# A diffusion layer on eight cores: adaLN by rows, an earlier gate chain, and the head norm's work dealt out anew

## What was changed

The adaLN product is turned round. Before, blocks of w_ada were the stationary operand and the two columns of silu(c) were streamed; now silu(c) is stationary and 512 columns of w_ada are streamed. ACT copies the two rows that result into `modrow` (two buffers in SBUF, each of two rows in one that was there already), and PE transposes them into columns. PE's product alternates between two banks, and the transposes between two others. The constant with identity and masks goes ahead of w_ada in SyncE's queue, the fourteen other constants go to a queue of ACT, and VectorE waits for them after the adaLN columns, not ahead of them.

In the groups, a block's gates are now computed at the end of the block before, and the sums, exponents and weights that follow from them in the first group of the block itself, where all stood at the end of the block before.

In the loop, VectorE no longer subtracts the mean and multiplies by the gate. It writes minus mean times reciprocal deviation into `nmh` (128 x 8, new), ACT normalises h with four scaled and biased copies, and GpSimd multiplies by the gate where it multiplied by the reciprocal deviation. The orders of the loop's lists on ACT and VectorE change with it: the reciprocal deviation stands ahead of the second half of `h2T_ev`, and `z_sum` ahead of `den`. `B_FIRST` holds the first group of each block; the new semaphores, `s_adaps`, `s_modrow` and `s_hsh`, count the adaLN products, the rows copied and the shifts written.

```diff
...
 B_LAST = [max(n for n in range(NG) if BLOCK_OF[n] == b) for b in range(NB)]
+B_FIRST = [min(n for n in range(NG) if BLOCK_OF[n] == b) for b in range(NB)]
 B_NT = [sum(GT[n] for n in range(NG) if BLOCK_OF[n] == b) for b in range(NB)]
...
     rden = sb("rden", [128, 2, 8])
+    nmh = sb("nmh", [128, 8])
     st1 = sb("st1", [128, 2, 6])
...
         sp.dma_start(out=b_adaT[:], in_=b_ada_d).then_inc(s_cT, 16)
+        sp.dma_start(out=cst[:], in_=cst_d).then_inc(s_cst, 16)
         for blk in range(4):
             sp.dma_start(out=wa[blk], in_=w_ada_d[:, blk * 512:(blk + 1) * 512].rearrange("(k p) n -> p k n", p=128)).then_inc(s_wa[blk], 16)
-        sp.dma_start(out=cst[:], in_=cst_d).then_inc(s_cst, 16)
-        for dst, src in ((flags, flags_d), (bsT, bsT_d), (qkw, qkw_d), (qkb, qkb_d),
-                         (fcw, fcw_d), (fcb, fcb_d), (cwk, cw_d), (xe, xe_d), (ef, ef_d), (gbo, gbo_d.partition_broadcast(128)),
-                         (gbs, gb_d.rearrange("a b -> (a b)").partition_broadcast(128)),
-                         (lng, lng_d.partition_broadcast(128)), (mngT, mngT_d), (ln1c, ln1c_d)):
-            sp.dma_start(out=dst[:], in_=src).then_inc(s_consts, 16)
         def load_group(n):
...
             if i >= 2:
-                sp.wait_ge(s_hn, i - 1)
+                sp.wait_ge(s_y, i - 1)
             sp.dma_start(out=og_in[i % 2], in_=og_d[i]).then_inc(s_ogin[i % 2], 16)
...
         pe.wait_ge(s_siluc, 1)
-        for blk in range(4):
-            b = blk % 2
-            pe.wait_ge(s_wa[blk], 16)
+
+        def ada_T(blk):
+
+            pe.wait_ge(s_modrow, blk + 1)
+            if blk == 0:
+                pe.wait_ge(s_cst, 16)
             if blk >= 2:
...
             for j in range(4):
-                for k in range(8):
-                    mm = pe.matmul(PB[2 + b][:, j * 2:j * 2 + 2], lhsT=wa[blk][:, k, j * 128:(j + 1) * 128], rhs=siluc[:, k, :], start=(k == 0), stop=(k == 7))
+                mm = pe.transpose(PB[2 + blk % 2][:, j * 2:j * 2 + 2], modrow[blk % 2][0:2, j * 128:(j + 1) * 128], ident[0:2, 0:2])
             mm.then_inc(s_adat, 1)
+
+        for blk in range(4):
+            pe.wait_ge(s_wa[blk], 16)
+            if blk >= 2:
+                pe.wait_ge(s_modrow, blk - 1)
+            for k in range(8):
+                mm = pe.matmul(PB[blk % 2][0:2, :], lhsT=siluc[:, k, :], rhs=wa[blk][:, k, :], start=(k == 0), stop=(k == 7))
+            mm.then_inc(s_adaps, 1)
+            if blk:
+                ada_T(blk - 1)
+        ada_T(3)
...
         slot_gates(0)
-        slot_sums(0)
         for n in range(NG):
...
                     v_mm(n, h)
+                if h == 1 and n in B_FIRST:
+                    slot_sums(BLOCK_OF[n])
                 if n and 2 * h < GT[n - 1]:
                     k_T(n - 1, h)
-                if h == 1 and n in B_LAST and n < NG - 1:
+                if h == 3 and n in B_LAST and n < NG - 1:
                     slot_gates(BLOCK_OF[n] + 1)
...
                     state_mm(n - 1)
-            if n in B_LAST and n < NG - 1:
-                slot_sums(BLOCK_OF[n] + 1)
         gate_sums(0, NT, 8)
...
         act.activation(out=siluc[:], in_=cT[:], func=AF.Sigmoid).then_inc(s_sig, 1)
+        for dst, src in ((flags, flags_d), (bsT, bsT_d), (qkw, qkw_d), (qkb, qkb_d),
+                         (fcw, fcw_d), (fcb, fcb_d), (cwk, cw_d), (xe, xe_d), (ef, ef_d), (gbo, gbo_d.partition_broadcast(128)),
+                         (gbs, gb_d.rearrange("a b -> (a b)").partition_broadcast(128)),
+                         (lng, lng_d.partition_broadcast(128)), (mngT, mngT_d), (ln1c, ln1c_d)):
+            act.dma_start(out=dst[:], in_=src).then_inc(s_consts, 16)
+        for blk in range(4):
+            act.wait_ge(s_adaps, blk + 1)
+            if blk >= 2:
+                act.wait_ge(s_adat, blk - 1)
+            act.activation(out=modrow[blk % 2], in_=PB[blk % 2][0:2, :], func=AF.Copy).then_inc(s_modrow, 1)
         act.wait_ge(s_consts, 16 * 14)
...
                 k_silu(n, h)
-                if h == 2 and n in B_LAST and n < NG - 1:
-                    slot_gates(BLOCK_OF[n] + 1)
+                if h == 2 and n in B_FIRST:
+                    slot_weights(BLOCK_OF[n])
                 if h == 2 and n == NG - 1:
...
             if n in B_LAST and n < NG - 1:
-                slot_weights(BLOCK_OF[n] + 1)
+                slot_gates(BLOCK_OF[n] + 1)
         own_exps()
...
+        def h_norm(c):
+            act.wait_ge(s_hsh, c + 1)
+            for h in range(4):
+                n, t = 4 * (c % 2) + h, Hq[c % 2][:, h * 128:(h + 1) * 128]
+                ins = act.activation(out=t, in_=t, func=AF.Identity, bias=nmh[:, n:n + 1], scale=rstd[:, n:n + 1])
+            ins.then_inc(s_hn, 1)
+
         def z_norm(c):
...
         for p in range(NT + 4):
+            if 0 <= p - 1 < NT:
+                h_norm(p - 1)
             if 0 <= p - 2 < NT:
...
                 z_norm(p - 3)
+            if p < NT:
+                h_rstd(p)
             if 0 <= p - 4 < NT:
                 h2T_ev(p - 4, 1)
-            if p < NT:
-                h_rstd(p)
...
         dve.tensor_copy(out=cstb[:], in_=cst[:]).then_inc(s_cstb, 1)
-        dve.wait_ge(s_consts, 16 * 14)
         for blk in range(4):
...
+        dve.wait_ge(s_consts, 16 * 14)
         for lo, hi, vec in ((0, 2, 1), (2, 6, 0)):
...
         slot_gates(0)
-        slot_totals(0)
-        slot_exponent(0)
         for n in range(NG):
...
                     k_weight(n - 1, h)
-                if h == 2 and n in B_LAST and n < NG - 1:
-                    slot_gates(BLOCK_OF[n] + 1)
+                if h == 0 and n in B_FIRST:
+                    slot_totals(BLOCK_OF[n])
+                if h == 1 and n in B_FIRST:
+                    slot_exponent(BLOCK_OF[n])
                 if h == 2 and n == NG - 1:
                     own_gates()
-                if h == 3 and n in B_LAST and n < NG - 1:
-                    slot_totals(BLOCK_OF[n] + 1)
             if n in B_LAST and n < NG - 1:
-                slot_exponent(BLOCK_OF[n] + 1)
+                slot_gates(BLOCK_OF[n] + 1)
         own_chunk_sums()
...
-        def h_center(c):
-
-            dve.wait_ge(s_hmv, c + 1)
-            dve.wait_ge(s_ogin[c % 2], 16 * (c // 2 + 1))
-            for h in range(4):
-                t = Hq[c % 2][:, h * 128:(h + 1) * 128]
-                ins = dve.scalar_tensor_tensor(out=t, in0=t, scalar=mv[:, 4 * (c % 2) + h, 0:1], in1=og_in[c % 2][:, h * 128:(h + 1) * 128], op0=ALU.subtract, op1=ALU.mult)
-            ins.then_inc(s_hn, 1)
+        def h_shift(c):
+            dve.wait_ge(s_hrs, c + 1)
+            if c >= 2:
+                dve.wait_ge(s_hn, c - 1)
+            n = 4 * (c % 2)
+            dve.scalar_tensor_tensor(out=nmh[:, n:n + 4], in0=mv[:, n:n + 4, 0], scalar=-1.0, in1=rstd[:, n:n + 4], op0=ALU.mult, op1=ALU.mult).then_inc(s_hsh, 1)
...
         for p in range(NT + 4):
-            if 0 <= p - 1 < NT:
-                h_center(p - 1)
+            if 0 <= p - 3 < NT:
+                z_sum(p - 3)
             if p < NT:
...
             if 0 <= p - 3 < NT:
-                z_sum(p - 3)
                 z_stats(p - 3)
...
                 masks(p + 1)
+            if p < NT:
+                h_shift(p)
...
-        def scale_h(c):
+        def gate_h(c):
             pool.wait_ge(s_hn, c + 1)
-            pool.wait_ge(s_hrs, c + 1)
+            pool.wait_ge(s_ogin[c % 2], 16 * (c // 2 + 1))
             if c >= 2:
                 pool.wait_ge(s_ytr, c - 1)
-            pool.tensor_tensor(out=yq[c % 2][:, 512:1024].rearrange("p (a b) -> p a b", a=4), in0=Hq[c % 2].rearrange("p (a b) -> p a b", a=4),
-                               in1=rstd[:, 4 * (c % 2):4 * (c % 2) + 4].unsqueeze(2).to_broadcast([128, 4, 128]), op=ALU.mult).then_inc(s_y, 1)
+            pool.tensor_tensor(out=yq[c % 2][:, 512:1024], in0=Hq[c % 2], in1=og_in[c % 2], op=ALU.mult).then_inc(s_y, 1)
...
             if 0 <= p - 1 < NT:
-                scale_h(p - 1)
+                gate_h(p - 1)
             if 0 <= p - 4 < NT:
...
```

More of the change, by code:

```diff
@@ L199, in build_nc @@
     m3acc = [acc0[:], m3b[:]]
+    modrow = [acc0[0:2, :], m3b[0:2, :]]
     mngT = sb("mngT", [128, 8])
@@ L255, in build_nc @@
     s_siluc = sem("silu_c")
-    s_adat = sem("ada_matmuls")
+    s_adaps = sem("ada_matmuls")
+    s_modrow = sem("modrow_copied")
+    s_adat = sem("modrow_transposed")
     s_mod = sem("mod_written")
@@ L331, in build_nc @@
     s_hrs = sem("headnorm_rstd")
-    s_hn = sem("h_centred_and_gated")
-    s_y = sem("h_scaled")
+    s_hsh = sem("h_shift")
+    s_hn = sem("h_normed")
+    s_y = sem("h_gated")
     s_ytr = sem("y_transposed")
@@ L910, in act_prog @@
         slot_gates(0)
-        slot_weights(0)
         for n in range(NG):
```

## What the kernel has to compute

```python
mod_x = silu(c) @ w_ada + b_ada            # adaLN: sh1, sc1, g1, sh2, sc2, g2; mod_c likewise from c_ctx
hx = x * (1 + sc1) + sh1
px = hx @ w_in                             # gMLP u, v; mLSTM q, k, v; o_pre; gates
ya = gmlp_mix(px[u], px[v])
hb = mlstm(conv3(px[q, k]), px[v], gates, state)  # from the context's final state; forward and reversed, summed
y  = head_norm([ya, hb]) * norm_g          # per head of 128; the second half also * sigmoid(o_pre)
x  = layer_norm(ALPHA * x + g1 * (y @ w_out))
f  = (silu(gate) * val) @ w_down           # val, gate = conv3((x * (1 + sc2) + sh2) @ w_up)
x  = layer_norm(ALPHA * x + g2 * f)
```

## Baseline

| what | value |
|---|---|
| time, median of 3 (lowest to highest) | 1319.13 us (1317.6 to 1322.02) |
| the profiled execution: its own time, and its span in the trace | 1322.12 us, 1320.6 us |
| PE busy | 1102.5 us (83%) |
| VectorE (DVE) busy | 875.9 us (66%) |
| GpSimd (POOL) busy | 620.7 us (47%) |
| ACT busy | 595.0 us (45%) |
| chain that ended last: PE, DVE, issue, ACT | 57%, 23%, 9%, 4% |
| busy of PE and DVE from 24 to 88 us (adaLN) | 54.71 us, 2.63 us of 64 |
| busy of PE and DVE from 690 to 760 us (in the loop) | 50.24 us, 62.94 us of 70 |

### One profiled run, no edit

The page is one execution under the profiler, slowest core; times in us unless marked ns, Lnnn a source line. Parts: engine busy times, 40 slices in busy tenths (PEclk is TensorE's granted clock), DMA queues, the critical chain, the costliest instruction groups (busy, mean ns, idle before and its releaser), DMA issues.

```text
span 1320.6 us, 21297 instructions; the slowest of 8 cores (1304.2 to 1320.6 us)
## 1 busy us (share of the span) xinstructions
PE 1102.5 (83%) x6646; PEld 593.9 (45%) x6646; DVE 875.9 (66%) x1939; ACT 595.0 (45%) x1111; POOL 620.7 (47%) x585
## 2 busy tenths in 40 slices
PE   2777899999988988973347777589999999999995
PEld 2775446464543443432234444334444444444442
DVE  0014544757579778786968999647777777756755
ACT  0006565444444544535636666656565656510000
POOL 3026733316027667571303654645555555434554
PEclk9998888999999998985568777889999999999998
DMA  9917991503014143251323574225464464233232
GB/s 198 255 40 218 208 265 65 193 2 128 2 33 142 56 156 103 75 169 55 104 65 117 132 153 132 100 48 65 49 68 53 53 68 49 33 116 128 99 128 80
DMA packets 110319, 138.64 MB, mean 105 GB/s; under 512 B 55296, under 2 KB 62720, under 8 KB 110208
## 3 DMA queue, kind: packets, MB, share of 16 engines
q1 hardware_dynamic: 54704, 114.22, 27.1%
q0 software_dynamic: 55504, 23.06, 15.2%
HBM read 137.24 MB, written 23.07 MB: 121 GB/s over the span
## 4 chain that ended last, share of the span: by engine, by line
PE 57%; DVE 23%; issue 9%; ACT 4%; SPq 4%; POOL 1%; DMA 1%; DVEq 1%; POOLq 0%; ACTq 0%
PE pball L820 22%; PE pball L838 11%; PE pball L566 6%; PE pball L575 5%; PE pball L629 4%; DVE s_arena L1432 3%; PE pball L510 2%; SPq L375 2%; DVE s_arena L1354 2%; PE pball L636 2%; DVE s_arena L1298 1%; DVE s_arena L1296 1%; DVE s_st L1445 1%; DVE s_arena L1440 1%; DVE s_arena L1413 1%
## 5 line engine op out<-in xcount | busy, mean ns | idle before, releaser
L820 PE MATMUL pball<-s_arena 128*128 128x512 bf16 x1344 | 292.6, 381 | 2.0 <-ACT s_arena L1041 2.0
L820 PEld LDWEIGHTS pball<-s_arena 128*128 128x128 bf16 x1344 | 132.0, 98 | 162.4 <-issue 5.5
L1542 POOL TENSOR_SCALAR s_arena<-s_arena,s_mod 128x512 bf16<-128x512 f32 (+1 forms) x144 | 108.8, 774 | 190.0 <-PE pball L575 73.1
L838 PE MATMUL pball<-s_arena 128*128 128x512 bf16 x672 | 145.4, 379 | 0.7 <-DMA s_arena<-w_down 0.7
L1077 ACT ACTIVATE s_xt<-pball,s_fcb,s_fcw 128x512 f32<-128x512 f32 x112 | 87.1, 778 | 82.1 <-PE pball L820 82.1
L629 PE MATMUL pball<-s_arena 128*128 128x512 bf16 x512 | 118.9, 385 | 3.5 <-ACT s_xt L930 3.0
L1483 DVE SCALAR_TENSOR_TENSOR s_xt<-pball,s_fcw,s_xt 128x504 f32<-128x504 f32 x112 | 82.7, 738 | 57.7 <-ACT s_xt L1077 57.7
L778 PE MATMUL pball<-s_arena 128*128 128x512 bf16 x256 | 83.5, 487 | 41.1 <-DVE s_arena L1440 40.7
L1640 POOL TENSOR_TENSOR s_arena<-s_xt 128x512 bf16<-128x512 f32 x56 | 71.3, 1272 | 98.5 <-ACT s_xt L1068 98.5
L566 PE MATMUL pball<-s_arena 128*128 128x512 bf16 (+1 forms) x448 | 114.2, 405 | 0.0
L1173 DVE SCALAR_TENSOR_TENSOR s_arena<-pball,s_cwk,s_arena 128x511 f32<-128x511 f32 (+1 forms) x56 | 39.8, 712 | 101.6 <-ACT s_arena L892 101.1
(11 more groups left out here) (201 smaller groups left out, 2107.7 us busy)
## 6 DMA issues: line engine op xcount, KB each, us to landing
s_arena<-xoT SPq DMA_DIRECT2D x12, 2048.0 KB, 9.9
s_arena<-w_ada SPq DMA_DIRECT2D x64, 256.0 KB, 3.7
s_arena<-w_up POOLq DMA_DIRECT2D x42, 256.0 KB, 4.9
s_arena<-w_ada SPq DMA_DIRECT2D x4, 2048.0 KB, 31.4
s_arena<-xT SPq DMA_DIRECT2D x4, 2048.0 KB, 8.4
s_xt<-x SPq DMA_DIRECT2D x16, 512.0 KB, 4.7
x1s<-s_arena SPq DMA_DIRECT2D x16, 512.0 KB, 2.9
s_arena<-x1s SPq DMA_DIRECT2D x16, 512.0 KB, 3.5
```

Source lines behind the costliest of these rows:

```text
L820: mm = pe.matmul(PB[2 * (u % 4) + w], lhsT=w_up[fc % NWU][:, w, k, :], rhs=h2T[:, k, g * 512:(g + 1) * 512], start=(k == 0), stop=(k == 7))
L838: mm = pe.matmul(PB[b + hlf], lhsT=gT[fc][:, i * 128:(i + 1) * 128], rhs=w_dn[fc][:, hlf * 512:(hlf + 1) * 512], start=(fc == 0), stop=(fc ...
L1542: ins = pool.tensor_scalar(out=hTs[sl % 2][:, k, g * W:(g + 1) * W], in0=xin[:, k, :], scalar1=mod[:, 8 + k, vec:vec + 1], scalar2=mod[:, ...
```

## Timing with the edit

Run time went down by 3.8%.

| | before | after |
|---|---|---|
| time, median | 1319.34 us | 1271.81 us (1261.65 to 1373.93, 4 runs) |
| ratio of the undisturbed runs, 95% interval | | 0.9616 (0.9567 to 0.9666) |
| the profiled execution: time, span of its slowest core | 1322.12, 1320.6 us | 1261.65, 1259.9 us |

The ratio is worth 51 us (0.0384 x 1319.34; 44 to 57 by the interval). The profiled execution is the fastest of its kernel, so the two traces differ by more, 61 us, than the runs do.

A forecast was written before the change was run, and what follows sets the result against it. Three stretches, each bound by something else (VectorE sets the loop's pace): head 23, gates 10 and loop 28 us sum to 61, so 1258 us; range 1238 to 1285.

The forecast's parts named there:

- The loop: 16 iterations of 11.48 us, paced by VectorE: centring and gating leave it, ACT limits at about 9.6 us; 28 us gained.
- the very risk that the forecast named: Loop: ACT waits at each hand-off until an iteration takes 14 us, costing 40 us; time 1326; chance of slower 0.03.
- The cost of 3.89 us: Loop: VectorE's centring and gating in one iteration, 3.89 us of its 10.68 busy, leaves VectorE.
- The head: adaLN before the first modulation: w_ada streamed as rows, modulation starts near 62 instead of 86.53; 23 us gained.
- The product's size: adaLN product: 32 matmuls of 512 streamed columns, 0.86 us each, four times 214 ns; 6.9 us a block.
- The gates: Block ends in the groups: PE's waits of 9.0 us for totals and 7.6 for softplus mostly hide; 10 us gained.

## Afterwards

### Why the prediction held, and where its steps were off

The forecast was 1258 us, a gain of 61; the measured gain is 51 us, by the ratio. The main cause of the outcome is the loop. With its part alone the kernel took 1293.77 us beside 1323.83 (30 us less), and the loop itself 163.9 us instead of 189.1. With the adaLN part alone the kernel gained 18 us, with the gates' part alone 7.

**The loop.** The step was: VectorE sets the pace at 11.48 us, loses 3.89 us of centring and gating to ACT, and ACT then limits at 8.5 us busy and 9.6 us an iteration, 28 us in all. The mechanism was right: after the change ACT is busy 8.38 of 8.75 us. Two sizes were off. 11.48 us was an iteration of the slowest core, whose granted TensorE clock was 0.85 in it; five of the eight cores of the same execution stepped at 10.3 us in the median, one of them at a granted clock of 1.00 from 720 to 760 us. And 8.75 came out instead of 9.6. That the saving still came near the forecast, 1.6 us an iteration for 1.8, is luck: both ends were too high. In sum the loop became 24 us shorter on the median core, of the 28.

What the forecast treated as a side matter was the order on ACT. Most of the gain needs it: with all the work moved but the reciprocal deviation still last in ACT's iteration, the loop took 183.5 us; with it ahead of the last four copies that ACT makes out of PSUM in an iteration (`h2T_ev`), 163.9. The same new orders without the move gave 188.2. So the loop's gain belongs to the pair, and 19.6 us of it hang on one line's place. That is the very risk that the forecast named, an ACT waiting at each hand-off behind VectorE's shift; the new order takes it away.

The cost of 3.89 us itself, four pieces of centring and gating, was mostly a collision with GpSimd. With GpSimd's multiplication and addition of the first layer norm cut to two columns, a piece fell from 983 to 345 ns, and the loop from 189.1 to 174.2 us, with all the work still on VectorE. The forecast used the 3.89 us without asking what it was made of.

**The head.** The step was: w_ada has landed by 51 us, so modulation starts near 62, 23 us gained. It started at 68.9 on the median core, 17.3 us gained. The step that failed is the landing, and in two ways. First, the weights came later: the last block landed at 58.95 in the slowest core's trace, where it had landed at 50.01 before. Up to that landing the DMA packets of the trace moved 13.2 MB, 2.1 MB more than before (11.1): constants and context that for the most part used to land behind the weights now land ahead of the last block (the first context array at 57.03). At the 258 GB/s that the trace shows from 24 to 64 us, 2.1 MB are 8 us, an estimate that accounts for the delay; no run separates its parts. Second, modulation also needs the second context array, which the forecast left out. It landed at 68.3 us on the median core, and at 65.1 already in the kernel before, so with that order of loads 62 could not be reached. With the product by rows alone, and the constants left behind the weights, modulation also started at 69.0, because PE then waited 8.53 us for the identity: the constants' new queue earned nothing at this point.

The product's size was forecast at 6.9 us a block and measured at 7.03, but by luck, since two errors cancelled: the trace writes each float32 matmul as two records (64 for the 32 matmuls now, 256 for the 128 before, which the forecast took for 256 matmuls), and a record of 512 streamed columns takes 0.43 us, twice the 214 ns of one with 128 weight columns, not four times.

**The gates.** The step was: of 16.6 us of waits most hides, 10 us gained. From first modulation to the own tokens' gates the whole change took 9.0 us less, and the gates' part alone 8.3; just under 4 of that is the first block's chain, which the forecast had not looked at. So the size came out near 10 partly by luck: most of the waits did not hide. The wait for the totals fell from 9.0 to 2.0 us and the 7.6 us at the softplus went, but 7.9 us of waiting came in, for ACT to read the PSUM bank that the gate products share, which leaves 9.9 of the 16.6.

**The sum.** Head 6 us too high, loop 4, gates 1 to 2: 11 to 12, about the distance from 61 to 51. By the stages of the traces, head 17.3, gates 9.0 and loop 24.2 us make 50.5, and the median core ended 55.7 us earlier; the other 5 us lie outside these stages, or in medians that do not add up exactly, and no run tells which.

### What to carry to other kernels

When work moves from a full engine to another, look at the hand-offs that it creates, and put independent work of the receiving engine between producing a value and needing its answer: here one line's place was worth 19.6 us, the move without it 6. A VectorE instruction with both tensors in SBUF that is slow on average (983 ns here) but has a short minimum (336 ns) may be waiting for GpSimd: look at what GpSimd runs at that time. Here either engine offered a cure: less work on GpSimd, or the work taken off VectorE. And a load put ahead of others delays them: follow every array that the next step needs, not only the one in view.

### What the hardware showed that was not expected

A tiny instruction can wait as long as a large one. The shift on VectorE is 128 x 4 with two SBUF inputs; its minimum was 150 ns, its median 620 and its maximum 1679 ns after the change, and in two neighbouring iterations with the work moved but the reciprocal deviation still last on ACT it took 1.72 and 2.18 us. GpSimd's multiplications and additions of 128 x 1024 took 2.34 to 2.37 us in the loop after the change. Over all eight cores after the change, the 32 shifts that began with no GpSimd tensor operation running took at most 165 ns, and the 96 that began during one had a median of 620. The Trainium skill, page "SBUF — State Buffer", section "Who interferes with whom", says that a VectorE instruction with two SBUF inputs contends with a GpSimd instruction that reads SBUF. The same page of the Trainium skill, section "Summary: rules for kernel authors", says that the second of them to issue blocks until the first finishes. The runs here agree: 983 against 345 ns for the centring, with and without GpSimd's work.

PE's clock differed between cores of one run in the loop. Windows of the kernel before from 720 to 760 us, core 1 and then core 2; after the five engines come the granted clock, the DMA share and GB/s:

```profile
720.00:760.00 40.00, 27.75 (x218) 16.62 (x216) 36.85 (x85) 23.21 (x63) 23.86 (x15) 0.79 0.56 136
```

```profile
720.00:760.00 40.00, 25.20 (x267) 17.03 (x266) 36.51 (x102) 27.59 (x74) 28.43 (x18) 1.00 0.68 161
```

At 1.00 (2.4 GHz) core 2 has 267 matmul records in the 40 us, at a mean of 0.79 core 1 has 218. The loop took 198.2 us on core 1 and 188.9 on core 2, which is somewhat over half of the difference between their spans, 1320.6 and 1304.2 us. After the change, in the profiled execution, all eight cores' loops lie between 162.7 and 166.5 us. What makes one core's clock fall and not another's is not settled, nor whether the lower clock made the loop longer.
